# When ScalarE takes the softmax exponentials: moved to the head of each step of the projection phase

## The chip, the cores and the metric

The kernel runs on one core of a Trainium2 chip. The metric is the device time of one execution in microseconds (us). Five engines work side by side, each through its own list of instructions in order: TensorE (PE in the profile, its weight loads PEld), VectorE (DVE), ScalarE (ACT), GpSimd (POOL) and SyncE (SP, which issues most DMAs). They meet only at semaphores. TensorE writes into eight PSUM banks of 128 x 512 floats, and a bank is handed on by two counters: `filled` (TensorE has written it) and `freed` (the reader is done).

## The reference, cut to what matters

One decoder layer on 512 prompt rows and 8 sample rows: RMS norm, one wide projection, then two branches, a state-space scan and a dilated sliding-window attention, gated and projected back. The change touches only the attention of the prompt:

```python
q = _rope(_rmsnorm(q.reshape(b, t, ATT_HEADS, ATT_HEAD_DIM), q_norm_w), pos)
k = _rope(_rmsnorm(k.reshape(b, t, ATT_HEADS, ATT_HEAD_DIM), k_norm_w), pos)
# for each of the head groups (128, 1), (512, 4), (2048, 16) as (window, dilation):
s = jnp.einsum('brnqhd,brnkhd->brnhqk', qb, kc).astype(F32) * ATT_SCALE
s = jnp.where(mask[None, None, :, None], s, -jnp.inf)
lse = jax.nn.logsumexp(s, axis=-1)
p = jnp.exp(s - lse[..., None])
o = jnp.einsum('brnhqk,brnkhd->brnqhd', p.astype(v.dtype), vc)
```

There are 24 heads of 64, eight in each group. Only in the first group (window 128) does a block of 128 queries also see the block of keys before its own.

## The kernel before, in words

**Exact products from halves.** Each float32 operand is split into a high part (a rounding cast) and a low part (the rest), and each product is three matmuls: high x high, low x high, high x low. A weight item `i` (128 x 2048 floats) is split by the step `("split", i)`: ScalarE casts `wH` from `raw` (L1263, shown as L1221, the line of the helper `cp` that records every copy), VectorE subtracts to get `wL` (L1603). The cast waits for the weights' DMA and for TensorE's end on item `i-2`, whose place it takes.

**The first phase.** It projects q, k and v and does the attention of the prompt at the same time. The 24 heads lie in six blocks of four heads (numbered 0 to 5 here). A block has 14 slots: five for q (four tiles of 128 prompt rows, q0 to q3, and one of the 8 sample rows, q4), five for k (k0 to k4), four for v. In a slot TensorE makes one such projection (`rows`, L701, or `vcols`, L714: 24 matmuls), and every engine then does the side work that the function `slot(j)` puts behind it. The function builds one list, `PLAN`, and each engine walks through it and takes the steps it has a part in; so the order in the list is the order on every engine.

The steps of a q or k tile are: `copy` (ScalarE squares, `sq` L1331; VectorE sums per head, `ss` L1716), one slot later `norm` (ScalarE `ss`/`rst`, a logarithm L1357 and an exponential L1360 that make the scale; VectorE `qn` L1726 scales the tile out of its bank and so frees that bank, then `t` L1730; GpSimd the other half of the rotation, L1162), one later `roped` (VectorE `st` L1743), one later `turn` (TensorE transposes into bank 6, L737; ScalarE copies to `qT` or `kT`, the step's L1372 or L1376, shown as L1221, and frees bank 6). The projections of q and k and the turns of v share a ring of three banks, 0 to 2.

**The attention of a block is done in the slots of the next block**, four heads `n` in two pairs, at offsets from a plan of their own (`side_steps`). The steps of a head are: `scores` (TensorE L749; VectorE scales, masks and takes the row maximum, L1756, L1759, L1761), `prev` (first group only: the same against the block of keys before, L761, L1767 to L1773; the last instruction, `nm`, is what the exponentials wait for), `exps` (ScalarE, L1385: four activations of 128 x 128 that also sum; in the first group three more, L1389), `probs` (TensorE transposes into bank 5, L770, and in the first group also into bank 6, L775; ScalarE copies bank 5 to `PT` and frees it, VectorE copies bank 6), and `values` (TensorE L790, L794 into bank 7; ScalarE copies to `oU`). Bank 6 thus serves both the turns of q and k tiles, which ScalarE frees, and the transposes L775.

In block 1 and block 2 (heads 0 to 7, first group) `exps` stands in slots q2 and q3 for the first pair and in k4 and the first v slot for the second. In blocks 3, 4 and 5 it stands in q1 and q2, and in k3 and k4. The last block's heads are worked in two v slots and behind them.

**After that** come the sample rows' attention, the state-space branch and the output projections, in which the change has no part.

The end of `slot(j)` is where the change lies: `mine` holds the attention's steps of this slot.

```python
        mine = at.get(j, [])
        step("roped", 2)
        step("norm", 1)
        step("copy", 0)
        step("turn", 3)
        ...
        out.extend(x for x in mine if x[0] == "exps")
        out.extend(x for x in mine if x[0] != "exps")
```

Of the kernel before, what the change touches and what calls it, by code (L numbers as in the profile page):

```python
# [98 lines left out]
def plan():  # L99


    out = [("squares",), ("split", 0), ("init",)]
# [34 lines left out]
    def slot(j):  # L137

        def step(op, ago):
            if 0 <= j - ago < len(rows):  # L140
                i, t = rows[j - ago]
                if ITEMS[i][0] != "v" and (op != "turn" or t < NT):
                    out.append((op, i, t))

        mine = at.get(j, [])
        step("roped", 2)
        step("norm", 1)
        step("copy", 0)
        step("turn", 3)
        if j < len(rows) and ITEMS[rows[j][0]][0] == "v":  # L150
            out.append(("vcopy", rows[j][0], rows[j][1] // 2, rows[j][1] % 2))
        for ago, op in ((1, "vturn"), (1, "vrows")):
            if 0 <= j - ago < len(rows) and ITEMS[rows[j - ago][0]][0] == "v" and rows[j - ago][1] % 2:
                out.append((op, rows[j - ago][0], rows[j - ago][1] // 2))
        out.extend(x for x in mine if x[0] == "exps")
        out.extend(x for x in mine if x[0] != "exps")

    for j, (i, t) in enumerate(rows):
        if t == 0 and ("split", i + 1) not in out:
            out.append(("split", i + 1))  # L160
        out.append(("vcols", i, t // 2, t % 2) if ITEMS[i][0] == "v" else ("rows", i, t))
        if j == 0:
            out.append(("rope",))
        slot(j)
# [6 lines left out]
    for d in range(late):  # L171
        out += za_steps[len(za_steps) * d // late:len(za_steps) * (d + 1) // late]
        slot(j + d)
# [1974 lines left out]
```

How the kernel before makes its waits and increments, by code:

```python
    def take(self, pe, key):  # L330
        assert key not in self.uses, key
        if self.frees:
            pe.wait_ge(self.freed, self.frees)
        self.uses[key] = len(self.uses) + 1
        self.frees += 1
# [1 line left out]
    def full(self, eng, key):  # L338
        eng.wait_ge(self.filled, self.uses[key])
# [8 lines left out]
    def link(self, ins):  # L349
        self.n += 1
        ins.then_inc(self.sem, 1)
        self.eng.wait_ge(self.sem, self.n)
# [285 lines left out]
            def barrier():  # L638
                nbar[0] += 1
                if nbar[0] < 3:
                    pe.drain().then_inc(S["phase_ended"], 1)
                    pe.wait_ge(S["phase_ended"], 5 * nbar[0])
# [4 lines left out]
            def proj_cols(i, units, tile, kind, j):  # L647
                srcH, srcL = {"bs": (yH, yL), "ba": (oH, oL), "wo": (mH, mL)}.get(kind, (xH, xL))
                nk = SHAPES.get(kind, (KD,))[0]
                if kind == "ba":
                    pe.wait_ge(S["o_low_ready"], HP)
                for s in units:
                    bk = [cm_bank(i, s, hf) for hf in range(2)]
                    for hf in range(2):
                        if tile in (None, 0):
                            bk[hf].take(pe, ("cm", i, s, hf))
                    for k in range(nk) if tile is None else (tile,):
                        if kind == "bs" and j == 0:
                            pe.wait_ge(S["y_low_ready"], k + 1)
                            if k == 0:
                                pe.wait_ge(S["sample_y_low_ready"], 1)
```

## Time and profile before

| | |
|---|---|
| three runs, us | 1142.77, 1147.64, 1149.57 (median 1147.64) |
| the profiled execution | 1142.77 us, its span 1141.0 us |
| mean granted TensorE clock | 0.955 |
| PE busy | 1044.9 us (92%), 8834 matmuls |
| DVE busy | 687.6 us (60%) |
| ACT busy | 528.9 us (46%) |
| POOL busy | 235.9 us (21%) |
| DMA | 198.31 MB, mean 174 GB/s |

The span is the time from the first to the last instruction of one execution; the time of that execution is 1.8 us longer. The first phase runs from about 34 us to about 376 us of it. An engine's busy time is its sum over instructions; matmuls are pipelined, so that a busy TensorE need not be at its peak. The granted clock is given in tenths of full speed, 2.4 GHz; the lower level of TensorE is 1.2 GHz.

### The profile page before, as it was taken

How to read it: one execution, taken by the hardware profiler on the slowest of the kernel's cores; microseconds unless marked ns; L12 is line 12 of the kernel's file. 1: busy time of each engine (PE TensorE's matmuls, PEld its weight loads, DVE VectorE, ACT ScalarE, POOL GpSimd, SP SyncE). 2: the span in 40 equal slices, each digit the busy share in tenths (PEclk: the TensorE clock that was granted, in tenths of full speed). 3: DMA queues.
4: the chain of work that ended last, by engine and by line, in shares of the span. 5: the costliest groups of instructions: out<-in, count | busy, mean ns of one | idle time of the engine just before them, and what ended most of it. 6: DMA issues, size and time to landing. Idle time of an engine off the chain costs nothing.

```text
span 1141.0 us, 22371 instructions
## 1 busy us (share of the span) xinstructions
PE 1044.9 (92%) x8834; PEld 990.3 (87%) x8834; DVE 687.6 (60%) x1082; ACT 528.9 (46%) x1266; POOL 235.9 (21%) x293
## 2 busy tenths in 40 slices
PE   3999898898988999868999999999998999699998
PEld 2999788888888898758998998998998999599998
DVE  6867574656566491365676777776754567833432
ACT  5335465555645542014546556546444766621210
POOL 0312121323232000000221121211210789400000
PEclk9999999999999999567999999999999999799999
DMA  9543443445420373461345433552566989243221
GB/s 361 222 176 112 189 159 125 149 167 185 185 89 25 103 258 130 132 219 49 118 167 223 188 157 164 202 215 93 226 237 259 369 327 386 99 149 112 75 103 48
DMA packets 30313, 198.31 MB, mean 174 GB/s; under 512 B 4537, under 2 KB 6809, under 8 KB 20705
## 3 DMA queue, kind: packets, MB, share of 16 engines
q1 hardware_dynamic: 25712, 183.35, 42.6%
q0 software_dynamic: 4496, 13.54, 3.1%
q8 instruction: 70, 1.15, 0.4%
q14 instruction: 35, 0.28, 0.1%
HBM read 180.16 MB, written 104.70 MB: 250 GB/s over the span
## 4 chain that ended last, share of the span: by engine, by line
PE 63%; DVE 15%; ACT 11%; issue 6%; DMA 3%; SPq 0%; POOL 0%; DVEq 0%; ACTq 0%; POOLq 0%
PE bank L667 35%; PE bank L701 8%; PE bank L714 4%; ACT wH L1221 4%; DVE cacc L1624 2%; PE bank L889 2%; PE bank L843 2%; ACT Sx L1385 1%; DMA w_raw<-in_weights 1%; PE bank L981 1%; PE bank L963 1%; DVE yL L2029 1%; DMA slot<-in_state_ssm 1%; PE bank L955 1%; PE bank L790 1%
## 5 line engine op out<-in xcount | busy, mean ns | idle before, releaser
L667 PE MATMUL bank<-xH,wH 128*128 128x260 f32 x976 | 206.7, 293 | 9.7 <-DVEq L1547 7.6
L1603 DVE TENSOR_TENSOR wL<-w_raw,wH 128x2048 fp32r<-128x2048 f32 (+1 forms) x63 | 145.5, 2310 | 116.0 <-ACT wH L1221 114.7
L667 PE MATMUL bank<-xH,wL 128*128 128x260 f32 x976 | 198.1, 285 | 0.0
L667 PE MATMUL bank<-xL,wH 128*128 128x260 f32 x976 | 197.6, 284 | 0.0
L667 PEld LDWEIGHTS bank<-xH,wH 128*128 128x128 f32 x976 | 152.0, 191 | 17.5 <-issue 14.9
L1221 ACT CAST wH<-w_raw 128x2048 fp32r<-128x2048 f32 (+1 forms) x63 | 119.0, 1889 | 95.7 <-PE bank L667 82.4
L701 PE MATMUL bank<-wH,xH 128*128 128x256 f32 x480 | 144.4, 301 | 18.3 <-DVEq L1547 11.4
L667 PEld LDWEIGHTS bank<-xH,wL 128*128 128x128 f32 x976 | 152.0, 190 | 0.0
L667 PEld LDWEIGHTS bank<-xL,wH 128*128 128x128 f32 x976 | 151.9, 190 | 0.0
L701 PE MATMUL bank<-wL,xH 128*128 128x256 f32 x480 | 138.7, 289 | 0.0
L701 PE MATMUL bank<-wH,xL 128*128 128x256 f32 x480 | 138.4, 288 | 0.0
L701 PEld LDWEIGHTS bank<-wH,xH 128*128 128x128 f32 x480 | 94.2, 196 | 24.5 <-issue 19.9
L701 PEld LDWEIGHTS bank<-wH,xL 128*128 128x128 f32 x480 | 94.7, 197 | 0.0
L701 PEld LDWEIGHTS bank<-wL,xH 128*128 128x128 f32 x480 | 94.5, 197 | 0.0
L1162 POOL TENSOR_TENSOR t<-qn,ropeB 128x128 f32<-128x128 f32 (+1 forms) x120 | 60.8, 526 | 147.7 <-DVE qn L1726 147.3
L1624 DVE SCALAR_TENSOR_TENSOR cacc<-buf,wcv,cacc 128x544 f32<-128x544 f32 x72 | 56.5, 784 | 16.6 <-ACT cacc L1298 14.3
L714 PE MATMUL bank<-xH,wH 128*128 128x260 f32 x192 | 57.1, 297 | 0.0
L1473 ACT ACTIVATE Lb<-bank,nac 128x128 f32<-128x128 f32 x128 | 36.4, 367 | 43.1 <-PE bank L941 39.9
L1189 POOL TENSOR_TENSOR Eb<-Eb,CT 128x512 f32<-128x512 f32 x32 | 53.9, 1705 | 11.6 <-ACT Eb L1464 11.6
L714 PE MATMUL bank<-xL,wH 128*128 128x260 f32 x192 | 55.0, 286 | 0.0
L714 PE MATMUL bank<-xH,wL 128*128 128x260 f32 x192 | 55.0, 286 | 0.0
L667 PE MATMUL bank<-yH,wH 128*128 128x260 f32 x256 | 51.6, 282 | 2.1 <-DVE yL L2032 2.1
(290 smaller groups left out, 2113.8 us busy)
## 6 DMA issues: line engine op xcount, KB each, us to landing
w_raw<-in_weights SPq DMA_DIRECT2D x62, 1024.0 KB, 5.2
out_kvs<-in_cache SPq DMA_DIRECT2D x16, 2044.0 KB, 10.8
ring<-in_cache SPq DMA_DIRECT2D x48, 256.0 KB, 3.0
slot<-in_state_ssm SPq DMA_DIRECT2D x16, 512.0 KB, 6.4
out_ssm_s<-slot POOLq DMA_DIRECT2D x16, 512.0 KB, 6.8
out_kvs<-in_cache SPq DMA_DIRECT2D x8, 508.0 KB, 6.6
out_kvp<-st POOLq DMA_DIRECT2D x18, 128.0 KB, 3.7
out_kvp<-vv POOLq DMA_DIRECT2D x18, 128.0 KB, 5.2
```

What stands on the lines that cost most here:

```text
L667: mm = pe.matmul(bk[hf].tile[:, 0:HALF], wslot(w, i)[:, k, s * P:(s + 1) * P], x[:, k, hf * HALF:(hf + 1) * HALF], start=(k == 0 and n == ...
L701: mm = pe.matmul(bk.tile[:, 0:HC], x[:, kk, row_columns(t)], wslot(w, i)[:, kk, :], start=(kk == 0 and n == 0), stop=(kk == KD - 1 and n = ...
L714: mm = pe.matmul(bk.tile[:, 0:HALF], wslot(w, i)[:, k, unit * P:(unit + 1) * P], x[:, k, hf * HALF:(hf + 1) * HALF], start=(k == n == 0), ...
L790: mm = pe.matmul(bk.tile[e * HD:(e + 1) * HD, t * P:(t + 1) * P], vv[:, x % 2, t, h * HD:(h + 1) * HD], PT[:, e, t, :], start=(t == 0), st ...
L843: mm = pe.matmul(banks[6].tile[:, c:c + B + 1:B], KT[:, n % 2, hp, :], qd[:, q0, :], start=True, stop=True, skip_group_check=True)
L889: mm = pe.matmul(banks[7].tile[o:o + HD, hp * B + b:hp * B + b + 1], ring[:, m % RING, h * HD:(h + 1) * HD], pTs[:, g, h, b:b + 1], start= ...
L1162: ins = nc.gpsimd.tensor_tensor(o[:, :, y, :], v[:, :, 1 - y, :], rb, ALU.mult)
L1189: nc.gpsimd.tensor_tensor(Eb[:, u % 2, e, :], Eb[:, u % 2, e, :], CT[:, 0:T], ALU.mult).then_inc(S["scaled_c_ready"], 1)
L1221: return nc.scalar.copy(out, in_)
L1473: ins = A(Lb[:, e, c, :], banks[5 + e].tile[:, c * P:(c + 1) * P], ACT.Exp, bias=nac[:, c, n:n + 1])
L1603: TT(wL[:, i % 2, 0:k * n], raw[:, i % 2, 0:k * n], wH[:, i % 2, 0:k * n].bitcast(F32), ALU.subtract)\
L1624: ins = STT(out=cacc[:, :], in0=bb[:, w:w + CONV], scalar=wcv[:, cu, w:w + 1], in1=cacc[:, :], op0=ALU.mult, op1=ALU.add)
```

## The change

In `slot(j)` the line that puts the slot's `exps` steps into the list stands ahead of `roped`, `norm`, `copy` and `turn` instead of behind them. Nothing is added or left out.

```diff
         mine = at.get(j, [])
+        out.extend(x for x in mine if x[0] == "exps")
         step("roped", 2)
         step("norm", 1)
         step("copy", 0)
         step("turn", 3)
         ...
-        out.extend(x for x in mine if x[0] == "exps")
         out.extend(x for x in mine if x[0] != "exps")
```

Only ScalarE has a part in `exps`, so only ScalarE's order changes; the lists of the four other engines are the same row by row.

ScalarE in block 2, slots q2 and q3, before (`Sx` are the scores and then the probabilities, `qT` the turned tile q0 out of bank 6, `sq` the squares of q2 and q3):

```order
L1357 ACTIVATE ss_63<-ss_63,epsc 128x4
L1360 ACTIVATE rst_64<-ss_63 128x4
L1331 ACTIVATE sq_62<-bank1 128x256
L1385 ACTIVATE Sx_53,lst_52<-Sx_53,nm_70 128x128 x4
L1389 ACTIVATE Sx_53,l2_68<-Sx_53,nm_70 128x128 x3
L1357 ACTIVATE ss_63<-ss_63,epsc 128x4
L1360 ACTIVATE rst_64<-ss_63 128x4
L1331 ACTIVATE sq_62<-bank2 128x256
L1221 COPY qT_55<-bank6 128x2x32x4
L1385 ACTIVATE Sx_53,lst_52<-Sx_53,nm_70 128x128 x4
L1389 ACTIVATE Sx_53,l2_68<-Sx_53,nm_70 128x128 x3
L1221 COPY PT_54<-bank5 128x512
```

The same stretch of ScalarE in the changed kernel:

```order
L1385 ACTIVATE Sx_53,lst_52<-Sx_53,nm_70 128x128 x4
L1389 ACTIVATE Sx_53,l2_68<-Sx_53,nm_70 128x128 x3
L1357 ACTIVATE ss_63<-ss_63,epsc 128x4
L1360 ACTIVATE rst_64<-ss_63 128x4
L1331 ACTIVATE sq_62<-bank1 128x256
L1385 ACTIVATE Sx_53,lst_52<-Sx_53,nm_70 128x128 x4
L1389 ACTIVATE Sx_53,l2_68<-Sx_53,nm_70 128x128 x3
L1357 ACTIVATE ss_63<-ss_63,epsc 128x4
L1360 ACTIVATE rst_64<-ss_63 128x4
L1331 ACTIVATE sq_62<-bank2 128x256
L1221 COPY qT_55<-bank6 128x2x32x4
L1221 COPY PT_54<-bank5 128x512
```

Each group of seven exponentials has moved ahead of the scale, the square and (the second group) the copy out of bank 6 that stood before it.

ScalarE in block 2, from the second pair's first exponentials (slot k4) to its second (first v slot), before:

```order
L1385 ACTIVATE Sx,lst<-Sx,nm 128x128 x4
L1389 ACTIVATE Sx,l_68<-Sx,nm 128x128 x3
L1221 CAST wH<-w_raw 128x2048
L1357 ACTIVATE ss<-ss,epsc 8x4
L1360 ACTIVATE rst<-ss 8x4
L1221 COPY kT<-bank 128x2x32x4
L1221 COPY vT<-bank 128x63x4
L1221 COPY vT<-bank 128x8
L1385 ACTIVATE Sx,lst<-Sx,nm 128x128 x4
L1389 ACTIVATE Sx,l_68<-Sx,nm 128x128 x3
```

The same stretch in the changed kernel, from the same exponentials to the same copy `kT` (tile k2) out of bank 6:

```order
L1385 ACTIVATE Sx,lst<-Sx,nm 128x128 x4
L1389 ACTIVATE Sx,l_68<-Sx,nm 128x128 x3
L1357 ACTIVATE ss<-ss,epsc 128x4
L1360 ACTIVATE rst<-ss 128x4
L1331 ACTIVATE sq<-bank 8x256
L1221 COPY kT<-bank 128x2x32x4
L1221 CAST wH<-w_raw 128x2048
L1385 ACTIVATE Sx,lst<-Sx,nm 128x128 x4
L1389 ACTIVATE Sx,l_68<-Sx,nm 128x128 x3
L1357 ACTIVATE ss<-ss,epsc 8x4
L1360 ACTIVATE rst<-ss 8x4
L1221 COPY kT<-bank 128x2x32x4
```

The copy of tile k2 out of bank 6, which stood ahead of the second group of exponentials, now stands behind it.

## Rows read from the trace of the kernel before

**Rows 1.** The page's chain that ended last, by engine.
```profile
PE 63%; DVE 15%; ACT 11%; issue 6%; DMA 3%; SPq 0%; POOL 0%; DVEq 0%; ACTq 0%; POOLq 0%
```

**Rows 2.** Waits, whole span: who waited, for whom, us in total, times, longest.
```profile
ACT ss L1357 <- DVE ss L1716: 68.2, 37, 5.7
...
PE bank L775 <- ACTq L1224: 6.4, 7, 2.1
```

**Rows 3.** VectorE's timeline, blocks 1 and 2: start, us, operation.
```profile
81.39 0.17 DVE L1773 TENSOR_SCALAR nm<-mst 128x4 f32<-128x4 f32 x1
...
111.45 0.17 DVE L1773 TENSOR_SCALAR nm<-mst 128x4 f32<-128x4 f32 x1
...
144.15 0.17 DVE L1773 TENSOR_SCALAR nm<-mst 128x4 f32<-128x4 f32 x1
...
173.25 0.17 DVE L1773 TENSOR_SCALAR nm<-mst 128x4 f32<-128x4 f32 x1
```

**Rows 4.** ScalarE's timeline, block 2, slots q2 and q3 (brackets: idle before).
```profile
144.80 0.38 ACT L1331 ACTIVATE sq<-bank 128x256 f32<-128x256 f32 x1 [1.48 <-PE bank L701]
145.08 0.39 ACT L1385 ACTIVATE Sx<-Sx,nm 128x128 f32<-128x128 f32 x1
...
147.87 0.30 ACT L1357 ACTIVATE ss<-ss,epsc 128x4 f32<-128x4 f32 x1
...
148.57 0.59 ACT L1221 COPY qT<-bank 128x256 f32<-128x256 f32 x1
149.27 0.40 ACT L1385 ACTIVATE Sx<-Sx,nm 128x128 f32<-128x128 f32 x1
```

**Rows 5.** TensorE's timeline, transposes into bank 6, blocks 1 and 2.
```profile
87.70 0.55 PE L775 MATMUL bank<-con,Sx 128*128 128x128 f32 x3 [0.35 <-ACTq L1224]
...
118.11 0.55 PE L775 MATMUL bank<-con,Sx 128*128 128x128 f32 x3 [1.86 <-ACTq L1224]
...
149.25 0.55 PE L775 MATMUL bank<-con,Sx 128*128 128x128 f32 x3 [0.67 <-ACTq L1224]
...
180.39 0.55 PE L775 MATMUL bank<-con,Sx 128*128 128x128 f32 x3 [2.11 <-ACTq L1224]
```

**Rows 6.** ScalarE's timeline, block 2, slot k4 and first v slot.
```profile
174.76 0.40 ACT L1385 ACTIVATE Sx<-Sx,nm 128x128 f32<-128x128 f32 x1
...
177.48 1.88 ACT L1221 CAST wH<-w_raw 128x2048 fp32r<-128x2048 f32 x1
...
179.70 0.58 ACT L1221 COPY kT<-bank 128x256 f32<-128x256 f32 x1
```

**Rows 7.** The chain in order of time: start, us, what.
```profile
180.94 4.40 PE bank L714 x24
...
262.92 4.59 PE bank L701 x24
...
267.95 2.86 PE bank L701 x24
```

**Rows 8.** A stretch: its us, busy of PE, PEld, DVE, ACT, POOL, clock, DMA.
```profile
112.00:122.00 10.00, 7.47 (x60) 6.82 (x59) 6.98 (x15) 9.54 (x37) 2.55 (x5) 1.00 0.12 31
```

**Rows 9.** Timelines at block 4's start (TensorE) and block 5's (ScalarE, VectorE).
```profile
262.92 0.35 PE L701 MATMUL bank<-wH,xH 128*128 128x256 f32 x1 [3.04 <-DVEq L1547]
...
315.20 0.30 ACT L1357 ACTIVATE ss<-ss,epsc 128x4 f32<-128x4 f32 x1 [2.16 <-DVE ss L1716]
...
318.25 0.40 ACT L1385 ACTIVATE Sx<-Sx,nm 128x128 f32<-128x128 f32 x1 [0.55 <-DVE nm L1761]
...
319.70 0.42 DVE L1726 TENSOR_TENSOR qn<-bank,rst 128x256 f32<-128x256 f32 x1
```

**Rows 10.** ScalarE's timeline, block 4, slots k3 and k4, and the next cast.
```profile
290.26 0.40 ACT L1385 ACTIVATE Sx<-Sx,nm 128x128 f32<-128x128 f32 x1
...
293.49 0.30 ACT L1357 ACTIVATE ss<-ss,epsc 128x4 f32<-128x4 f32 x1 [1.58 <-DVE ss L1716]
...
297.20 1.91 ACT L1221 CAST wH<-w_raw 128x2048 fp32r<-128x2048 f32 x1 [0.17 <-ACT PT L1221]
```

**Rows 11.** ScalarE's timeline at the end of the phase.
```profile
368.51 0.60 ACT L1221 COPY vT<-bank 128x260 f32<-128x260 f32 x1 [4.02 <-PE bank L714]
```

## The prediction
> **What bounds the kernel now.** I read the page's chain of work first, then the waits over the whole span, then the timelines of TensorE, ScalarE and VectorE side by side for one block with the first head group and one without. The chain runs through TensorE for 63% and through VectorE and ScalarE for 26% [rows 1]: TensorE is the bound, and what these two cost is what they make it wait. ScalarE has time to spare: it waits 68.2 us in all for per-head sums alone, while the waits of TensorE for bank 6 (the transposes L775) are 6.4 us [rows 2]. The question is therefore not how much work ScalarE has, which the change leaves as it is, but which of its small results comes later, and whether TensorE stands at that result. There are three such results: `exps` itself (wanted by the transposes of `probs`), the scale `rst` (wanted by `qn`, which frees a projection's bank), and the copies `qT`/`kT` (which free bank 6). The change makes the first earlier and the two others later.
>
> **How much earlier.** `exps` can start when VectorE has written `nm`. In block 2 that is at 144.15 + 0.17 = 144.3 [rows 3], and ScalarE started it at 145.08, having waited for TensorE to end tile q2 [rows 4]. So the first pair starts 0.7 us earlier. A group of seven takes 147.87 - 145.08 = 2.8 us [rows 4], and from the logarithm L1357 to the copy `qT` 148.57 - 147.87 = 0.7 us pass, the copy itself taking 0.6 us.
>
> **Blocks 1 and 2, first pair.** TensorE's order in slot q3 is the turn of q0 into bank 6, the transposes L770, then L775 into bank 6, which must wait until ScalarE has copied `qT` away. In the trace L775 already stood 0.67 us for that [rows 5]. Now the copy stands behind both groups of exponentials: 144.3 + 2.75 (group) + 0.7 (scale and square) + 2.75 (group) + 0.7 (scale and square) + 0.6 (copy) + 0.1 = 151.9, against 149.25 [rows 5]: TensorE starts 2.65 us later, and sits idle 0.67 + 2.65 = 3.3 us. About 0.6 us comes back one slot later, where L775 of the pair's other head also waited 0.67 us (the same wait, one of the 7 in [rows 2]) and TensorE is now the late one. In block 1 the same sum starts at 81.39 + 0.17 = 81.6 [rows 3], and its copy is 0.25 us shorter: 81.6 + 7.35 = 88.9 against 87.70 [rows 5], +1.2, of which 0.5 comes back in the same way. It is less here because TensorE's tile q2 ran at the lower clock and ended later, so ScalarE had stood idle longer ahead of `exps`. Block 1 +0.7, block 2 +2.05.
>
> **Blocks 1 and 2, second pair.** In slot k4 and the first v slot the copy of tile k2 stood between the two groups, at 179.70, and L775 followed at 180.39 after 2.11 us of idling [rows 5, 6]. Now it stands behind the second group: 173.25 + 0.17 = 173.4 [rows 3], + 2.75 (group) + 0.7 (scale, square) + 0.7 (copy of k1) + 1.8 (cast `wH`, [rows 6]) + 2.75 (group) + 0.45 (scale) + 0.6 (copy of k2) + 0.1 = 183.25, against 180.39: +2.85. The cast itself starts at 177.6 instead of 177.48 [rows 6], so the weights are not late. In block 1: 111.45 + 0.17 = 111.6 [rows 3], + 9.3 (its two copies are 0.25 us shorter each) = 120.9 against 118.11 [rows 5]: +2.8, and about 0.65 comes back at tile k3, where TensorE had waited for VectorE. Block 1 +2.15, block 2 +2.85.
>
> **The clock.** After 3.04 us of idling in front of tile q2 [rows 9] a projection of 24 matmuls took 4.59 us instead of 2.86, and after 2.11 us 4.40 [rows 7]; after the 1.86 us in block 1 the granted clock stayed 1.00 [rows 8]. So the lower level, 1.2 GHz for 2.4, costs 1.5 to 1.7 us each time that TensorE starts again from such a stop. Two of the four stops are lengthened across that size: block 2's first pair (0.67 to 3.3 us: +1.7) and block 1's second pair (1.86 to about 4.7 us: +1.6). Block 2's second pair had lost its clock already, and block 1's first pair stays near 1.5 us.
>
> The Trainium skill says the same of the direction ("TensorE: Matmul & The Clock Gate", Part 1: the default state is throttled, and activity releases the throttle). By that rule an idle stretch is paid twice, and the sum is the one with both clock terms; without it the sum would be 3.3 us smaller. The trace agrees as far as its 4.59 us against 2.86 go.
>
> **Blocks 3, 4 and 5.** No L775 there. At the first pair, `exps` (slot q1) stands ahead of the scale of q0. VectorE comes to `qn` of q0 at 319.70, TensorE's tile q2 waits for it (3.04 us of idling at block 4's same place), and ScalarE had made the scale long before, from 315.20 [rows 9]. Now ScalarE sits at `exps` until `nm` comes, starts at 318.25 [rows 9] as before, ends at 319.9, and makes the scale until 320.45: `qn` and TensorE are 0.75 us late. At the second pair (k3, k4) the exponentials start 0.3 us earlier, at 289.95 for 290.26, and the second group fills the 1.58 us in which ScalarE waited for sums [rows 10]; the logarithm and the copies queue behind it. ScalarE's list from 289.95: group 1.65, scale, square and copy 1.5, group 1.65, the same 1.45, copy of `PT` 0.75, and the cast starts at 296.95 for 297.20: 0.25 us early, and as the chain goes through this cast, a gain. TensorE waits about 1.0 us more for bank 6 at the turn of k1, and has it back at the transposes that follow, where it had stood for `PT`. Per block +0.75 - 0.25 = +0.5, times 3 = +1.5.
>
> **The end of the phase.** One group now stands ahead of the copy `vT`, in front of which ScalarE had idled 4.02 us [rows 11]. The copy comes 0.7 us late, TensorE waits that long for its bank and is due back at the next transposes. I count 0; if it is not given back, +0.7, and if the cast behind it (0.85 us earlier) counts, -0.8.
>
> **Sum.** Bank 6: 0.7 + 2.05 + 2.15 + 2.85 = 7.75. Clock: 1.7 + 1.6 = 3.3. Blocks 3 to 5: 1.5. Together +12.5 us, on the profiled execution 1142.77 + 12.5 = 1155.3. That execution is the fastest of the three; the median is 4.9 us above it, and the changed kernel's runs should scatter the same way, so I forecast 1147.6 + 12.5 = 1160. Nothing behind the phase takes it back: these engines go through one list, and at the phase's end all of them meet.
>
> **Rivals.**
> *A, given back.* TensorE also stands at each block's start (3.04 us, [rows 9]). If that stop had a fixed end, block 2's delay would be swallowed there: 3.0 us and the 1.7 us of clock behind it, and of block 1's some 1.7 us at block 2's start, so 12.5 - 6.4 = +6, and +4 if one clock term fails too: 1152 to 1154. Against it: the stop is released by VectorE (DVEq), whose work there follows a cast that itself waits for TensorE's last v tile, so the whole chain moves along.
> *B, faster.* One mechanism: the transposes of `probs` are what TensorE stands for, and their operand now comes sooner. If the 6.4 us of L775 [rows 2] went away with it, and the 1.5 us of clock behind the 2.11 us stop [rows 5, 7], the time would be 1147.6 - 7.9 = 1140. It decides where the copy out of bank 6 ends before TensorE arrives at L775. Against it: the releaser named in all four rows is ScalarE's queue (ACTq, the freeing of a bank), not `Sx`, and that freeing now stands behind the exponentials. The Trainium skill's advice leans this way ("Perfetto Trace Analysis", Optimization Strategies: when the matmul engine is idle waiting for others, speed up what blocks it); by it one would move `exps` forward, but what blocks here, by the rows, is the copy.
> *C, dearer.* TensorE loses its clock at more places: block 1's first pair (stop near 1.5 us) and the second pairs of blocks 3 to 5, where the waits are moved about: 4 x 1.6 = 6.4, so +19, 1166.5. Against it: [rows 8], full clock behind 1.86 us.
>
> **Chances.** The forecast 0.67, its own range +8 to +17 (without the clock terms 9.2, less a little; with two more of them and the end of the phase 16.5), so 1155.5 to 1165. A 0.15, B 0.06, C 0.12. The range takes in most of C and of A: 1151 to 1168. What a measurement can tell from no change is 0.5%, 5.7 us. Faster by more: 0.05, nearly all of B. Within it: 0.14, most of A and the rest of B. Slower by more: 0.81.
>
> **What would show it.** Right: L775 of blocks 1 and 2 behind `ACTq` with the longest stops of about 3.3 and 4.7 us and a total near 15 us instead of 6.4; the copy of `qT` directly behind the second group's scale; a projection of 4.4 to 4.6 us behind each of these stops; VectorE's `qn` of q0 in blocks 3 to 5 waiting about 0.8 us for `rst`, and blocks 3 to 5 each about 0.5 us longer; everything behind the phase unchanged but shifted by 12 us. Wrong: the L775 waits gone or at most 6 us (then B, or bank 6 is freed in a way I misread); the stops as forecast, but block 3 beginning less than 5 us later than before (A); clock losses at new places (C).

## The result, and the profile after

| us | before | changed |
|---|---|---|
| median of four runs each | 1146.72 | 1163.79 (1162.29 to 1164.48) |
| ratio, 95% interval | | 1.016 [1.0137, 1.0182] |
| the profiled execution, span | 1141.0 | 1160.2 |
| PE busy | 1044.9 (92%) | 1051.2 (91%) |
| ACT busy | 528.9 (46%) | 527.6 (45%) |
| mean granted clock | 0.955 | 0.947 |

The change makes the kernel slower by 1.6%. Run again beside other kernels it gave 1.0138 [1.0105, 1.0171]. Two stray executions, one of 4156.6 us (of a kernel of the experiments) and one of 1989.05 us (of the kernel before), are left out of the ratios and medians. The prediction was 1160 us and a loss of 12.5 us; measured are 15 to 18 us: the medians are 17.1 and, run again, 15.2 us apart, and the two ratios make 18 and 16 us. The direction came out, and so did the four delays at bank 6; what the clock costs behind them was put too low, and what blocks 3 to 5 cost too high.

The waits of TensorE in the stretch from 34 to 410 us of the changed kernel (who waited, for whom, us in total, times, longest) answer to [rows 2]:

```profile
PE bank L775 <- ACTq L1224: 16.8, 6, 4.7
PE bank L701 <- DVEq L1547: 13.4, 6, 3.7
PE bank L737 <- ACTq L1224: 3.4, 5, 0.8
```

The stops in front of the transposes into bank 6 have grown from 6.4 to 16.8 us, and the releaser is the same, ScalarE's freeing of the bank. The four that [rows 5] shows, in TensorE's timeline after the change (start, us, operation, idle before it):

```profile
89.50 0.69 PE L775 MATMUL bank<-con,Sx 128*128 128x128 f32 x3 [3.35 <-ACTq L1224]
...
123.88 0.90 PE L775 MATMUL bank<-con,Sx 128*128 128x128 f32 x3 [4.51 <-ACTq L1224]
...
158.66 0.90 PE L775 MATMUL bank<-con,Sx 128*128 128x128 f32 x3 [3.57 <-ACTq L1224]
...
193.43 0.90 PE L775 MATMUL bank<-con,Sx 128*128 128x128 f32 x3 [4.73 <-ACTq L1224]
```

0.35, 1.86, 0.67 and 2.11 us have become 3.35, 4.51, 3.57 and 4.73. ScalarE's timeline at the third of them, against [rows 4]:

```profile
151.17 0.40 ACT L1385 ACTIVATE Sx<-Sx,nm 128x128 f32<-128x128 f32 x1 [4.91 <-DVE nm L1773]
...
154.58 0.39 ACT L1385 ACTIVATE Sx<-Sx,nm 128x128 f32<-128x128 f32 x1
...
157.27 0.29 ACT L1357 ACTIVATE ss<-ss,epsc 128x4 f32<-128x4 f32 x1
...
157.97 0.59 ACT L1221 COPY qT<-bank 128x256 f32<-128x256 f32 x1
```

In this stretch of block 2 ScalarE stands 4.91 us for `nm`, then runs both groups, and only then the scale, the square and the copy that lets L775 go. The chain of the changed kernel shows what the tiles behind these four stops cost (start, us, 24 matmuls; such a tile takes 2.86 us at full clock, [rows 7]):

```profile
90.19 4.25 PE bank L701 x24
...
124.78 4.07 PE bank L714 x24
...
159.56 3.76 PE bank L701 x24
...
194.33 5.03 PE bank L714 x24
```

**Where the time went.** TensorE's tile q2 of each block gives a clean mark in every trace. The table has the start of that tile in block 1, in us of the span; the length of each block, from one such mark to the next; the end mark, which is the start of the first whole projection behind the phase (48 matmuls in the chain, `x48`); and the rest of the span behind it:

| trace | q2 of block 1 | block 1 | block 2 | block 3 | block 4 | block 5 and end | end mark | rest |
|---|---|---|---|---|---|---|---|---|
| before | 78.93 | 62.75 | 63.94 | 57.30 | 57.40 | 68.75 | 389.07 | 751.9 |
| before, again | 78.70 | 62.28 | 63.94 | 57.45 | 57.42 | 68.78 | 388.57 | 757.5 |
| changed | 79.58 | 68.92 | 71.75 | 58.74 | 58.38 | 66.17 | 403.54 | 756.7 |
| changed, again | 79.21 | 70.25 | 72.14 | 58.81 | 58.44 | 66.15 | 405.00 | 754.8 |

From the first mark to the end mark the phase became 13.8 us longer (6.2, 7.8, 1.4, 1.0, -2.6), 14.1 against the second trace of before; the second trace of the changed kernel has 15.7 and 15.9. Blocks 1 and 2 carry all of it. The rest of the 19.2 us between the first two spans is 0.65 us ahead of the first mark and 4.8 us behind the end mark. The second trace of before is 5.6 us longer than the first behind the end mark, too: this is treated with the experiments.

### The profile page after: what moved, and what is told of

Read it like the earlier page. It is cut to its first block, busy times and chain, and to the rows that moved or that the text cites. A ratio compares the mean times of both kernels' runs of the same rounds, so it can differ in the third digit from the quotient of the medians.

```text
span 1160.2 us, 22371 instructions
## 1 busy us (share of the span) xinstructions
PE 1051.2 (91%) x8834; PEld 997.9 (86%) x8834; DVE 690.0 (59%) x1082; ACT 527.6 (45%) x1266; POOL 235.9 (20%) x293
## 3 DMA queue, kind: packets, MB, share of 16 engines
q8 instruction: 70, 1.15, 0.4%
## 4 chain that ended last, share of the span: by engine, by line
PE 62%; DVE 14%; ACT 12%; issue 6%; DMA 3%; POOL 3%; SPq 0%; DVEq 0%; ACTq 0%; POOLq 0%
PE bank L667 34%; PE bank L701 7%; PE bank L714 4%; ACT wH L1221 3%; ACT Sx L1385 2%; DVE cacc L1624 2%; PE bank L889 2%; PE bank L843 2%; PE bank L963 1%; DMA slot<-in_state_ssm 1%; POOL outer L1201 1%; PE bank L981 1%; POOL slot L1206 1%; PE bank L955 1%; DVE yL L2029 1%
## 5 line engine op out<-in xcount | busy, mean ns | idle before, releaser
L667 PE MATMUL bank<-xH,wL 128*128 128x260 f32 x976 | 197.9, 285 | 0.0
L667 PEld LDWEIGHTS bank<-xH,wH 128*128 128x128 f32 x976 | 151.8, 191 | 17.1 <-issue 14.3
L701 PE MATMUL bank<-wH,xH 128*128 128x256 f32 x480 | 145.1, 302 | 20.5 <-DVEq L1547 13.4
L1385 ACT ACTIVATE Sx<-Sx,nm 128x128 f32<-128x128 f32 x96 | 37.3, 390 | 48.5 <-DVE nm L1761 32.2
```

The source lines that it names most:

```text
L667: mm = pe.matmul(bk[hf].tile[:, 0:HALF], wslot(w, i)[:, k, s * P:(s + 1) * P], x[:, k, hf * HALF:(hf + 1) * HALF], start=(k == 0 and n == ...
L701: mm = pe.matmul(bk.tile[:, 0:HC], x[:, kk, row_columns(t)], wslot(w, i)[:, kk, :], start=(kk == 0 and n == 0), stop=(kk == KD - 1 and n = ...
L1385: ins = A(Sx[:, n % 2, t, :], Sx[:, n % 2, t, :], ACT.Exp, bias=nm[:, n % 2, t:t + 1], accum_out=lst[:, g, t, h:h + 1])
```

## The experiments

Kernels that were timed together share the runs of the kernel before. In the diffs `mine` is the list of the attention's steps in a slot, as in the section on the change, and `...` stands for lines left out. Where it isn't said otherwise they are against the kernel before.

### The kernel before, again

> The kernel before, unchanged, for a second trace of it. The first pair of traces differs by 19.2 us of span: 0.65 us ahead of the projection phase, 13.8 us in it, and 5.2 us behind 857 us, in stretches that the change doesn't touch (the stage that loads the sample rows' states, and the last 1151 matmuls). Theory: those 5.2 us are differences from execution to execution, so this trace, too, may be 1 to 5 us longer than the first behind 857 us, with the phase up to 376 us within 0.5 us of it. Rival: the shift of the phase changes what the late stages collide with; then this trace has the late stages of the first trace of before within 1 us.

Measured: 1147.9 us, span 1146.1 against the first 1141.0, though the phase ends 0.5 us earlier (table above). The chain of both traces, last stretch (the first row is of the first trace of before, the second of this one):

```profile
999.04 138.09 PE bank L667 x1151
```

```profile
1001.80 140.47 PE bank L667 x1151
```

The same 1151 matmuls took 138.1 or 140.5 us, and in the changed kernel's trace 140.83. The second trace of before is as long there as that of the changed kernel. So about 5 us of the 19.2 us are scatter of stretches that the change doesn't touch, and the first trace of before was at the short end there. The medians of the kernel before lay between 1146.7 and 1148.1 us in all five sets of runs.

### Early exponentials in blocks 1 and 2 only, and in the others only

```diff
+        early = [x for x in mine if x[0] == "exps" and x[1] < 8]      # the other kernel: x[1] >= 8
+        out.extend(early)
         step("roped", 2)
         ...
-        out.extend(x for x in mine if x[0] == "exps")
+        out.extend(x for x in mine if x[0] == "exps" and x not in early)
```

> Only the exps of heads 0 to 7 (blocks 1 and 2) stand at the head of their slot, those of heads 8 to 23 where they stood before. Theory (bank 6 is freed late, and the clock is lost behind the longer stops): block 1 and 2 lose all that they lose in the full change, +13.4 us, and blocks 3 to 5 nothing: 1.011 to 1.013 of the kernel before. Rival (the loss is from the late scale rst in front of qn, which all blocks share): about +6 us, 1.005.

> Only the exps of heads 8 to 23 (blocks 3 to 5 and the end of the phase) stand at the head of their slot. Theory: +0.5 us per block, +1 to +2 us in all, 1.001. Rival (the late scale rst carries the loss): +6 us or more, 1.005. A part of the theory can be seen alone: TensorE's stop ahead of tile q2 of blocks 3 to 5 is 3.6 to 3.8 us instead of 3.04, and the tile behind it takes up to 0.9 us longer at the lower clock.

Measured: heads 0 to 7 alone 1.012 [1.0081, 1.0159], heads 8 to 23 alone 1.0012 [0.9988, 1.0036]. Together they make about the full change (1.016 and 1.0138). In the first of them block 1 took 70.5 us and block 2 71.6, about as in the second trace of the changed kernel, and blocks 3 and 4 57.4 each as before; its stops at the transposes into bank 6 add up to 16.8 us as in the full change (the line numbers are shifted by two):

```profile
PE bank L777 <- ACTq L1226: 16.8, 6, 4.7
```

In the second kernel blocks 3 and 4 took 57.5 us each, 0.1 to 0.2 us over the kernel before, although the stop at tile q2 had grown as forecast, against 3.04 us in [rows 9]:

```profile
PE bank L703 <- DVEq L1549: 12.0, 6, 3.7
```

So the late scale in blocks 3 and 4 costs its 0.65 us of stop, and that is nearly paid back by the earlier cast: counted from the start of tile q2, the cast `wH` behind the second pair starts 0.55 us sooner than before (33.7 us behind that mark for 34.3). The loss is that of the first head group. The rival of a loss shared by all blocks falls.

### The same stops with TensorE kept busy

Against the changed kernel, in TensorE's list (`item` is the weight item of the last projection; the two lines that note it are left out):

```diff
                     banks[5].take(pe, ("T", n))
+                    for r in range({0: 28, 4: 28, 2: 40, 6: 40}.get(n, 0)):
+                        pe.matmul(banks[5].tile[:, 0:HC], xH[:, r % KD, B:B + P], wslot(wH, item)[:, r % KD, :], start=True, stop=True)
```

> The full change, with extra matmuls ahead of the transposes L770 of heads 0 and 4 (28 each) and 2 and 6 (40 each) whose result is overwritten at once, so that TensorE works through the stops in front of L775. L775 can start no earlier than before; only the clock behind it can differ. Theory (TensorE pays each stop twice, by the lower clock behind it): the four tiles behind the stops take 2.9 to 3.1 us instead of 4.25, 4.07, 3.76 and 5.03, and the time is 5 us under the full change, 1.011 of the kernel before. Rival (the clock has no part, these tiles wait for something else): same as the full change or slower, 1.016 or more.

Measured: 1.0091 [1.0059, 1.0123], 1156.48 us: 7.3 and 6.5 us under the two medians of the changed kernel, with 136 matmuls more. They were timed in different sets, and the interval of the changed kernel's second ratio, 1.0105 to 1.0171, overlaps this one; the traces are the firmer evidence. TensorE's timeline at the first stop, with the extra matmuls L772 ahead of the transposes:

```profile
85.18 3.54 PE L772 MATMUL bank<-wH,xH 128*128 128x256 f32 x28
88.55 0.60 PE L774 MATMUL bank<-con,Sx 128*128 128x128 f32 x4
89.22 0.55 PE L779 MATMUL bank<-con,Sx 128*128 128x128 f32 x3
```

L779 (L775 in the changed kernel) comes at 89.22 against 89.50, in both traces 9.9 us behind the start of tile q2: the stop ends at the same time, only it is filled. The tiles behind the four stops, in this kernel's chain:

```profile
89.76 2.87 PE bank L702 x24
...
122.64 2.86 PE bank L716 x24
...
155.84 2.87 PE bank L702 x24
...
189.38 2.86 PE bank L716 x24
```

These four tiles took 11.46 us instead of 4.25 + 4.07 + 3.76 + 5.03 = 17.11: 5.65 us of the changed kernel's time is the lower clock at these tiles. Not all of that is loss, as the kernel before already pays for the last of them (4.40 us, [rows 7]). A fair count takes two kernels that kept the full clock (1.00) through blocks 1 and 2 and stand the same 3.71 us ahead of tile q2 of block 3: this one, and the kernel with heads 8 to 23 alone early. The stretch of both blocks, in that order (its us, busy of PE, PEld, DVE, ACT, POOL, clock, DMA, as in [rows 8]):

```profile
79.28:213.18 133.90, 125.98 (x1129) 120.17 (x1129) 82.59 (x161) 68.67 (x229) 28.66 (x55) 1.00 0.37 138
```

```profile
78.43:203.44 125.01, 111.45 (x993) 104.04 (x993) 81.67 (x161) 69.09 (x229) 28.26 (x55) 1.00 0.40 147
```

The stops of the first head group alone cost 133.90 - 125.01 = 8.9 us. Blocks 1 and 2 lost 14.0 us in the first pair of traces and 16.2 us in the second; 0.6 us of that is the longer stop ahead of block 3, and the remaining 4.5 and 6.7 us are what the change adds in lower clock. So the stops are somewhat over half of the loss in these blocks, and the clock a third to two fifths.

### The turn's copy ahead of the exponentials

Against the changed kernel:

```diff
+        step("turn", 3)
         out.extend(x for x in mine if x[0] == "exps")
         step("roped", 2)
         step("norm", 1)
         step("copy", 0)
-        step("turn", 3)
```

> The full change with one step more: in every slot the turn's copy out of bank 6 stands ahead of exps, then roped, norm and copy. Theory (what costs is the copy behind the exponentials, not the exponentials' early place): L775's stops fall from 16.8 us to under 6.4 us, no clock is lost behind them, blocks 1 and 2 end about 1 us each earlier than in the kernel before, blocks 3 to 5 within 0.3 us each of it: 0.996 to 0.999. Rival (the scales and squares, late behind the exponentials, carry a good part of the loss): still slower, 1.005 or more.

Measured: 1.0133 [1.0087, 1.018]. Here my theory, a gain over the kernel before, failed. The stops at L775 did fall, to 5.3 us, but 7.8 us (0.4 before) came up one step on, at the turn of the next tile (waits from 34 to 395 us):

```profile
PE bank L737 <- DVEq L1547: 7.8, 4, 2.5
PE bank L775 <- ACTq L1224: 5.3, 5, 2.4
```

VectorE's timeline ahead of the first of these stops shows why:

```profile
90.08 0.42 DVE L1726 TENSOR_TENSOR qn<-bank,rst 128x256 f32<-128x256 f32 x1 [1.91 <-ACT rst L1360]
90.65 0.67 DVE L1730 TENSOR_TENSOR t<-qn,ropeA 128x256 f32<-128x256 f32 x1
91.35 0.42 DVE L1716 TENSOR_REDUCE ss<-sq 128x4 f32<-128x256 f32 x1
91.69 0.15 DVE L1779 TENSOR_TENSOR lst<-lst,l 128x3 f32<-128x3 f32 x1
91.88 0.56 DVE L1783 COPY PT<-bank 128x384 f32<-128x384 f32 x1
```

Bank 6 has a second holder: after L775, VectorE must copy it out (L1783), and that copy stands in VectorE's list behind `qn`, which waits for the scale `rst`, which ScalarE now makes behind the exponentials. TensorE started the turn at 92.64, after 2.45 us. Blocks 1 and 2 took 66.5 and 69.7 us, 9.5 us more than before instead of 14.0. In the full change this wait doesn't show; that it was hidden there behind the longer one for ScalarE's copy is argued from the order of the lists. Both roads end at the same bank. With the copy first, the scale and the square are both still late, and this kernel doesn't tell them apart.

### The scale ahead, then scale and turn's copy ahead

Against the changed kernel:

```diff
-        out.extend(x for x in mine if x[0] == "exps")
         step("roped", 2)
         step("norm", 1)
+        out.extend(x for x in mine if x[0] == "exps")
         step("copy", 0)
         step("turn", 3)
```

The second kernel puts `turn` in front of `roped` as well, in the slots with exps only.

> The slot's order is roped, norm, exps, copy, turn: the exponentials still stand ahead of the square and of the copy out of bank 6, but the scale rst is made ahead of them. The kernel with the turn's copy first lost 1.3% although its L775 stops were short: bank 6 is also freed by VectorE, behind a qn that waits for the late rst. Theory now (either of the two results behind the exponentials is enough to stop TensorE at bank 6): with the copy still late, blocks 1 and 2 lose as in the full change, 6 and 7.5 us, blocks 3 to 5 nothing or a little gain: 1.010 to 1.014. Rival (the late scale is the real carrier and the late copy stops nobody by itself): 1.000 to 1.004.

> In the slots that hold exps, the turn's copy and norm stand ahead of them, only the square (copy) behind; the slots without exps are as before. Theory (the late copy and the late scale are the whole loss): blocks 1 and 2 within 1 us each of the kernel before, blocks 3 to 5 up to 0.5 us shorter each: 0.997 to 1.002, and no stop at bank 6 over 2.4 us. Rival (the square too holds bank 6, through the sums ahead of VectorE's copy): block 1 and 2 each 3 us or more longer, 1.005 or more.

Measured: scale ahead 1.0124 [1.0087, 1.0161], with 17.2 us of stops at the transposes into bank 6:

```profile
PE bank L776 <- ACTq L1225: 17.2, 6, 4.7
```

Scale and copy ahead: 1.0033 [1.0009, 1.0057]. So with the copy and the square late nearly all of the loss is there (blocks 1 and 2 13.4 us longer than before), with the scale and the square late (the kernel above) 9.5 us of it, and with the square alone late 2.8 us. No kernel had the scale alone late. What is left is the rival's third road, at half its size: block 2 was still 66.35 us, 2.4 over before, and block 1 0.4. VectorE's timeline there:

```profile
154.70 0.42 DVE L1720 TENSOR_REDUCE ss<-sq 128x4 f32<-128x256 f32 x1 [1.78 <-ACT sq L1335]
155.04 0.15 DVE L1783 TENSOR_TENSOR lst<-lst,l 128x3 f32<-128x3 f32 x1
155.23 0.56 DVE L1787 COPY PT<-bank 128x384 f32<-128x384 f32 x1
```

VectorE's sum waits for the late square, its copy out of bank 6 stands behind the sum, and TensorE's next turn waited 1.51 us for it. Its blocks 3 and 4 took 55.2 us each, 2.2 less than before, and its phase ended 1.7 us earlier than in the second trace of before; yet its time is 0.3% longer. In its one trace the difference lies behind the phase, which needed 761.7 us there; why is not known. Of the 2.2 us in blocks 3 and 4 some 1.5 are the clock, as the section on the two combinations shows.

### The early place only where it fills a hole

```diff
+        early = [x for x in mine if x[0] == "exps" and (8 <= x[1] < 20 and x[1] % 4 == 3)]
+        out.extend(early)
         step("roped", 2)
         ...
-        out.extend(x for x in mine if x[0] == "exps")
+        out.extend(x for x in mine if x[0] == "exps" and x not in early)
```

> Of all exps only those of heads 11, 15 and 19 (slot k4 of blocks 3 to 5) stand at the head of their slot. In the kernel before ScalarE idled 1.58 us ahead of that slot's scale, and TensorE stood 1.20 us at L770 for the copy that follows these exponentials. Theory: they fill the idle time, nothing that others wait for moves behind them (nothing is late in k3, whose exps stay where they were), the cast wH that follows starts 1.4 us earlier, and with it the rest of the block: 3 x 1.4 = -4.2 us, 0.996. Rival (the gain is lost at the next wait, TensorE's turn of k3 for VectorE): 1.000.

Measured: 0.9949 [0.992, 0.9977], 1140.94 us: a small gain, clear of the scatter, over the kernel before. ScalarE's timeline in block 3, slots k3 and k4, against the same place of block 4 in [rows 10]:

```profile
234.01 0.39 ACT L1387 ACTIVATE Sx<-Sx,nm 128x128 f32<-128x128 f32 x1
234.39 0.39 ACT L1387 ACTIVATE Sx<-Sx,nm 128x128 f32<-128x128 f32 x1
...
236.09 0.30 ACT L1359 ACTIVATE ss<-ss,epsc 128x4 f32<-128x4 f32 x1
...
238.32 1.91 ACT L1223 CAST wH<-w_raw 128x2048 fp32r<-128x2048 f32 x1 [0.17 <-ACT PT L1223]
```

The two groups run one behind the other (234.01 is the last of the first, 234.39 the first of the second), the hole of 1.58 us is filled, and the scale comes at 236.09 against 236.07 in the trace of before, as it waits for VectorE in any case. The cast starts at 238.32 against 239.77 there. Blocks 3 and 4 took 55.95 and 55.88 us against 57.3 and 57.4: 1.4 and 1.5 us, the forecast 1.4. The last block and the end gave 3.0 us; 1.5 of these are not the change's order but the clock, as tile q2 of block 5 took 3.09 us behind its stop of 3.04 us, for 4.59 before. On the other side tile q2 of block 2 took 4.61 us for 3.10.

### Two combinations

> Blocks 1 and 2 as in the kernel with the turn's copy first (exps early, but behind the copy out of bank 6), blocks 3 to 5 with only heads 11, 15 and 19 early. Theory: the two gains add up, about -2 - 4.2 = -6 us, 0.9945. Rival: one of them is not there, 0.996 to 0.998, or blocks 1 and 2 lose by the late scale and square, 1.000 or more.

Measured: 1.0062 [1.0036, 1.0088]. Its blocks 1 and 2 (69.0 and 68.9 us) lose as in the kernel with the turn's copy first, by 9.4 us of stops at the turn, and blocks 3 and 4 (54.4 and 57.0) gain.

The second combination leaves heads 0 to 7 as in the kernel before and gives heads 8 to 23 the order with scale and copy ahead:

```diff
+        exps = [x for x in mine if x[0] == "exps" and x[1] >= 8]
+        if exps:
+            step("turn", 3)
         step("roped", 2)
         step("norm", 1)
+        out.extend(exps)
         step("copy", 0)
-        step("turn", 3)
+        if not exps:
+            step("turn", 3)
         ...
-        out.extend(x for x in mine if x[0] == "exps")
+        out.extend(x for x in mine if x[0] == "exps" and x not in exps)
```

> Heads 0 to 7 as in the kernel before; in the slots that hold exps of heads 8 to 23, the turn's copy and norm stand ahead of them and only the square behind. In the kernel that did this for all heads, blocks 3, 4 and 5 were 2.2, 2.3 and 1.2 us shorter and block 2 2.4 us longer. Theory: the gain is blocks 3 to 5's alone, about -6 us in the projection phase, 0.9945 to 0.997. Rival: what that kernel lost behind the phase (its rest took 761.7 us, 4 us more than most) goes with blocks 3 to 5 and eats the gain: 0.999 or more.

Measured: 1.0014 [0.9997, 1.0031]. The time is in the rival's range; the theory's gain isn't there: blocks 3 and 4 were 56.7 us each (0.7 under before, not 2.2), the phase ended at 386.82, 1.7 and 2.2 us before the two marks of the kernel before, and that did not reach the time. The rival's reason doesn't fit, though, as the rest behind the phase, 756.8 us, was no longer than most. Why the same order had given blocks of 55.2 us the traces show. TensorE at tile q2 of block 3, first with heads 0 to 7 moved too, then here (the stop, and the tile in the chain):

```profile
208.97 0.36 PE L705 MATMUL bank<-wH,xH 128*128 128x256 f32 x1 [3.10 <-DVEq L1551]
```

```profile
208.97 3.10 PE bank L705 x24
```

```profile
204.70 0.53 PE L706 MATMUL bank<-wH,xH 128*128 128x256 f32 x1 [3.10 <-DVEq L1552]
```

```profile
204.70 4.61 PE bank L706 x24
```

The stop is the same 3.10 us, but the clock was lost behind it in one trace and kept in the other; in block 4 the two tiles took 4.36 and 3.08 us behind stops of 3.04 us. So the order itself is worth 0.7 us a block, and the other 1.5 us were the clock.

### The changed kernel, again

> The full change once more, for a second trace and more times on the chip that runs the kernel above. Theory: the phase ends at 403 to 404 us of the span again (14 to 15 us later than in the kernel before), L775's stops are 16.8 us again, and the rest behind the phase lies between 756 and 762 us like in the other traces: 1.014 to 1.016. Rival (part of the 19.2 us between the first two traces was lasting): a rest 4 us or more over that of the kernel before run beside it, 1.017 or more.

Measured: 1.0138 [1.0105, 1.0171], span 1159.8; stops 16.8 us again. The phase ended at 405.00, 1 us later than expected, as blocks 1 and 2 took 70.25 and 72.14 us; the stops had not grown, but the tiles behind them were slower (4.98 us behind the first, for 4.25). The rest was 754.8 us, just below the expected band, and its last 1151 matmuls took 139.5 us. The rival of a lasting part behind the phase has nothing for it here.

## Why the prediction came out as it did

**Right: the copies behind the exponentials.** TensorE's lateness against the first trace of before can be followed from stop to stop. Per stop, in us: by how much L775 itself came later, and what was added behind it by the time the next tiles had begun, where the forecast had the lower clock less what comes back.

| stop at L775 | L775 later, forecast | measured | behind it, forecast | measured |
|---|---|---|---|---|
| block 1, first pair | 1.2 | 1.15 | -0.5 | +1.1 |
| block 1, second pair | 2.8 | 2.84 | 1.6 - 0.65 = +0.95 | +1.0 |
| block 2, first pair | 2.65 | 2.59 | 1.7 - 0.6 = +1.1 | +0.8 |
| block 2, second pair | 2.85 | 2.80 | 0 | +1.0 |
| together | 9.5 | 9.4 | +1.55 | +4.0 |

(The first is 89.50 - 87.70 less 0.65, by which the changed kernel was late at the first mark, the last 193.43 - 180.39 less 10.24, by which it was late ahead of that pair.) The sum of durations from one trace was good to 0.1 us.

**Mis-sized: the clock term.** The two clock losses that were forecast came about as forecast. Two more were missed. Block 1's first pair was put at a stop near 1.5 us, because in the first trace tile q2 ran at the lower clock (4.61 us) and so filled the time. In the second trace of before, and in the changed kernel, that tile ran at the full clock, TensorE came to bank 6 1.8 us earlier, stood 3.35 us and lost the clock there. That made block 1's first pair +2.3 instead of +0.7, and +4.6 between the two second traces: the delay of 1.15 us that came out so well rests on the slow tile of one trace. And I priced each loss at 1.5 to 1.7 us from stops of 2.11 and 3.04 us. Behind 4.73 us the tile took 5.03 us instead of the 4.40 that block 2 had paid before, a term I had at zero. Block 1: forecast 4.45, measured 6.2. Block 2: forecast 6.6, measured 7.8, of which 0.6 is the longer stop ahead of block 3 that the forecast counts with blocks 3 to 5.

**Mis-sized the other way: blocks 3 to 5.** Forecast +1.5, measured 1.4 + 1.0 - 2.6 = -0.2 in the full change, and 1.0012 alone. The stop at tile q2 grew by 0.65 us, near the 0.75 of the forecast (3.71 for 3.04), and the cast's gain was 0.55 us instead of 0.25. Behind the stop a tile took 5.46 instead of 4.46 and 4.59 us in blocks 3 and 4, which the forecast had left out, but 3.08 in block 5, where the clock was not lost at all in both traces of the changed kernel. That alone is -1.5 us. The rest of the -2.6 is mostly stops that went away at the end of the phase, put at 0, with -0.8 named as possible: TensorE stood 4.4 us in that stretch instead of 5.2. Whether the full clock in block 5 is chance or a matter of when the stop falls, two traces of the changed kernel cannot say; the kernel with heads 8 to 23 alone lost it there (5.42 us).

**A step that was right for the wrong reason.** The forecast named three results that ScalarE could bring late, and let only the copy count for blocks 1 and 2. The run with the copy first shows that the late scale and square cost 9.5 us in blocks 1 and 2 even without it, through VectorE's copy of the same bank (1.0133; with the scale first and the copy late 13.4 us, 1.0124). In the full change this second road shows no stop of its own in the list of waits; the forecast had not looked at it, so that its four delays came out is in part luck; anyone who had mended the copy alone on the strength of the forecast would have gained little.

**The rivals.** A, given back at the next block's start: no, the stop at tile q2 was 3.71 us and moved along with the rest. B, faster: L770's waits for ScalarE (4.4 us for the freeing of bank 5, 0.9 us for `Sx`) did vanish from the list of waits, but the bank behind it ate them twice over. The rule that had been read in favour of this rival (the Trainium skill, "Perfetto Trace Analysis", Optimization Strategies: work on the engines that block the critical path) brought no gain when followed for this wait alone: another one stood right behind it, and that one grew from 6.4 to 16.8 us. C, dearer by the clock: in kind this is what came on top, at block 1's first pair, though not in blocks 3 to 5's second pairs. The time, 1163.8 us, lies between the forecast and C.

**What was only in the trace.** The medians stood 17.1 and 15.2 us over before, the phase 13.8 to 15.9 us. What remains is inside the scatter of the rest behind the phase, which in the traces of this study was between 751.9 and 761.9 us. What sets it wasn't found: of the two kernels with scale and copy ahead one had 761.7 us and the other 756.8, and the kernel with the extra matmuls had 761.9.

## What to carry to other kernels

Before work is moved forward in an in-order queue, list every small result that now stands behind it and which buffer each one frees. Here a copy, a scale and a square all led to one PSUM bank, and with two of them out of the way the third was still there. The early place paid only where the trace showed the engine idle ahead of the very next item and nobody waiting for what was passed: 0.5% for three of 24 heads. And stops of TensorE like these, 3.4 to 4.7 us, are to be counted with the slow tile behind them, which here was a third to two fifths of the loss. And before two orders are compared by the length of a block in one trace each, look at the clock behind the same stops: it was worth 1.5 us a block here, more than some of the orders.

## What the runs showed of the hardware

- The same stop did not always cost the clock: in block 1 the two short stops of 1.26 and 0.36 us (with small matmuls between) were followed by a tile of 4.61 us in one trace of the kernel before and by a full-clock tile in the other; behind 1.86 us in block 1 the second trace had 3.94 us, the first about 2.9 (granted clock 1.00, [rows 8]).
- Behind the same stops of 1.86 and 2.10 us in blocks 1 and 2 the kernel with heads 8 to 23 alone kept the full clock (1.00 over both blocks), while the second trace of before had tiles of 3.94 and 4.41 us. Behind 3.04 to 3.10 us ahead of tile q2 the tile took 4.4 to 4.6 us in most traces, but 3.1 us in some and 5.46 in three places.
- What the lower level of 1.2 GHz cost differed too: behind the same stop of 3.35 us the tile took 4.25 us in one trace of the changed kernel and 4.98 in the other; behind 3.71 us it took 5.46 us in blocks 3 and 4 and 3.08 in block 5, in both traces.
- 136 matmuls that nobody needed, put into the stops, made blocks 1 and 2 6.8 and 8.5 us shorter than in the two traces without them.
